# Reordering VectorE's bank sums and low parts against weight splits in a fused two-block network

**Profiler page.** How to read it: one execution, slowest core, us unless ns; L and a number is a source line. 1 busy time by engine, 2 the same in 40 slices (tenths; PEclk the granted TensorE clock), 3 DMA queues, 4 the chain that set the end, 5 groups by cost and what they waited for, 6 DMA issues and landing times.

```text
span 1740.9 us, 24343 instructions
## 1 busy us (share of the span) xinstructions
PE 1729.8 (99%) x9238; PEld 1493.7 (86%) x9238; DVE 1297.3 (75%) x1716; ACT 1020.2 (59%) x1417; POOL 48.9 (3%) x67
## 2 busy tenths in 40 slices
PE   9999999999999999999999999999999999999998
PEld 7888888888888888888889988888888998888887
DVE  7797677665877686756669787688777967588776
ACT  6675547454666655644555765755556656465544
POOL 1000000000000000000000000000000330000000
PEclk9999999999999999999999999999999999999999
DMA  9756655565765566565666554556567635355653
GB/s 317 205 156 187 182 159 155 172 192 186 240 194 158 170 182 174 151 182 171 186 199 194 183 192 158 190 175 202 184 193 233 188 127 181 124 165 187 194 184 113
DMA packets 210915, 317.10 MB, mean 182 GB/s; under 512 B 11824, under 2 KB 112816, under 8 KB 210288
## 3 DMA queue, kind: packets, MB, share of 16 engines
q1 hardware_dynamic: 208384, 303.70, 56.8%
q0 software_dynamic: 2416, 11.86, 1.9%
HBM read 314.47 MB, written 1.05 MB: 181 GB/s over the span
## 4 chain that ended last, share of the span: by engine, by line
PE 95%; DVE 2%; ACT 1%; DMA 1%; issue 1%; SPq 0%; DVEq 0%; ACTq 0%
PE bank L1736 52%; PE bank L1801 13%; PE bank L1854 9%; PE bank L1861 5%; PE bank L1768 3%; PE bank L2229 3%; PE bank L2284 2%; PE bank L1873 1%; PE bank L1887 1%; DVE weights_lo L1085 1%; PE bank L2146 1%; PE bank L2164 1%; PE bank L1834 1%; PE bank L1895 0%; PE bank L2070 0%
## 5 line engine op out<-in xcount | busy, mean ns | idle before, releaser
L1085 DVE TENSOR_TENSOR weights_lo<-weights_raw,weights_hi 128x1024 fp32r<-128x1024 f32 x560 | 669.4, 1234 | 230.8 <-ACT weights_hi L591 225.5
L591 ACT ACTIVATE weights_hi<-weights_raw 128x1024 fp32r<-128x1024 f32 x559 | 575.9, 1056 | 401.8 <-DMA weights_raw<-in_w_in_dram 181.3
L1736 PE MATMUL bank<-weights_hi,h_parts 128*128 128x512 f32 x1856 | 566.8, 391 | 0.3 <-DVE h_parts L1517 0.2
L1736 PEld LDWEIGHTS bank<-weights_hi,h_parts 128*128 128x128 f32 x1856 | 348.0, 188 | 73.3 <-DVE h_parts L1517 0.6
L1736 PE MATMUL bank<-weights_lo,h_parts 128*128 128x512 f32 x928 | 347.5, 389 | 0.0
L1736 PE MATMUL bank<-weights_hi,arena_parts 128*128 128x512 f32 x928 | 269.9, 390 | 0.0
L1736 PEld LDWEIGHTS bank<-weights_lo,h_parts 128*128 128x128 f32 x928 | 174.3, 188 | 35.5
L1736 PEld LDWEIGHTS bank<-weights_hi,arena_parts 128*128 128x128 f32 x928 | 173.6, 188 | 35.4
L1854 PE MATMUL bank<-h_parts,weights_hi 128*128 128x512 f32 x736 | 175.7, 391 | 0.5 <-DVE arena L1139 0.5
L1139 DVE TENSOR_REDUCE arena<-bank 128x256 f32<-128x512 f32 x172 | 118.6, 690 | 59.1 <-PE bank L1861 34.6
L1854 PEld LDWEIGHTS bank<-h_parts,weights_hi 128*128 128x128 f32 x736 | 135.7, 188 | 27.8 <-DVE arena L1139 1.2
(11 more groups left out here) (316 smaller groups left out, 1727.2 us busy)
## 6 DMA issues: line engine op xcount, KB each, us to landing
weights_raw<-in_w_in_dram SPq DMA_DIRECT2D x224, 512.0 KB, 3.7
weights_raw<-in_f_w_up_dram SPq DMA_DIRECT2D x96, 512.0 KB, 4.5
weights_raw<-in_f_w_down_dram SPq DMA_DIRECT2D x48, 512.0 KB, 4.0
weights_raw<-in_w_up_dram SPq DMA_DIRECT2D x40, 512.0 KB, 3.6
weights_raw<-in_c_w_pw_dram SPq DMA_DIRECT2D x24, 512.0 KB, 3.7
weights_raw<-in_ab_w_in_dram SPq DMA_DIRECT2D x20, 512.0 KB, 3.7
weights_raw<-in_w_out_dram SPq DMA_DIRECT2D x16, 512.0 KB, 3.6
weights_raw<-in_xa_wk_dram SPq DMA_DIRECT2D x16, 512.0 KB, 3.7
```

The source lines that it names most:

```text
L591: nc.scalar.activation(w_hi[:, q % SPLIT, 0:w], raw[:, n % RAW, 0:w], ACT.Copy).then_inc(hi_done, 1)
L1085: tt(w_lo[:, n % RAW, 0:w], raw[:, n % RAW, 0:w], w_hi[:, q % SPLIT, 0:w].bitcast(F32), ALU.subtract)\
L1736: return mm(bs[t][:, :], sp_[:, 2 * u + kk, t * P:(t + 1) * P], wp[:, kk, :], start=first and u == us[0] and kk == 0 and n == 0, stop=last ...
```

**Starting point.**

| what | value |
|---|---|
| median of 3 runs | 1742.79 us (1742.63 to 1744.27) |
| the profiled execution's own time | 1742.71 us |
| span in the profile | 1740.9 us |
| TensorE matmul (PE) busy | 1729.8 us, 99% |
| TensorE weight load (PEld) busy | 1493.7 us, 86% |
| VectorE (DVE) busy | 1297.3 us, 75% |
| ScalarE (ACT) busy | 1020.2 us, 59% |
| L1085, splits' low parts, x560 | 669.4 us, 1234 ns each |
| L1139, bank sums, x172 | 118.6 us, 690 ns each |
| chain that ended last | PE 95%, DVE 2%, ACT 1%, DMA 1%, issue 1% |

**Computes.**

```python
def hybrid_layer(x, mem, ...):
    h = rms_norm(x, norm_pre)
    proj = h @ w_in
    (sb_q, sb_k, sb_v, sb_z, ml_q, ml_k, ...) = jnp.split(proj, split_points, axis=-1)
    y_sb = flat(stick_breaking(heads(sb_q), heads(sb_k), heads(sb_v)))
    q_ml = jax.nn.silu(causal_conv(ml_q, conv_q))
    ...

def mixer_ab(x, ...):
    ...
    y_a = jax.nn.gelu(z_gate) * rg_lru(xr, w_gx, b_gx, w_ga, b_ga, lam)   # rg_lru ends in a scan over the tokens
    y_b = multi_scale_pool(z_pool, w_pool, b_pool, pool_scale)
    return jnp.concatenate([y_a, y_b], axis=-1) @ w_out

def conv_ffn(x, norm, w_up, dw_w, dw_b, w_down):
    h = rms_norm_2(x, norm) @ w_up
    g = causal_dwconv(h[..., :D_FF], dw_w, dw_b)      # 3 taps
    u = h[..., D_FF:]
    return (jax.nn.gelu(g) * u) @ w_down
```

**Modification.** Three places in VectorE's program change their order; no instruction is added or taken away, and no other engine's program is edited.

```diff
@@ layer(l), stick-breaking heads and mLSTM query @@
                     link(tt(e, e, con(C_LKM, TRI), ALU.mult), f"sblk{h}")
+                    if h == 2:
+                        all_of(feat(9), "mlq", (0, 1), 4)
...
-                all_of(feat(9), "mlq", range(4), 4)
+                all_of(feat(9), "mlq", (2, 3), 4)
@@ AB, low parts of the scanned rows @@
+            up_to(min(SC.split_at("ya1hi"), VC.split + 1))
             for n in range(2):
-                dve.wait_ge(act_done, after_act(f"ya{n}hi"))
+                dve.wait_ge(act_done, SC.at(f"ya{n}hi"))
                 link(tt(h_lo[:, 4 * n:4 * n + 4, :], feat(10 + n), h_hi[:, 4 * n:4 * n + 4, :].bitcast(F32), ALU.subtract), f"ya{n}lo")
@@ ffn(l), gate sums of block j @@
-                            both(sums[:, f, :], f"g{j}", f)
+                            both(sums[:, f, :], f"g{j}", f, 2 if j and i == 0 else None)
```

**Estimate beforehand.** The prediction took TensorE to bound the kernel, busy 1729.8 of 1740.9 us. It summed 1742.8 + 4.9 (feed-forward stalls) - 0.8 (attention and scan edits) = 1746.9 us, range 1742.3 to 1749.0.

**Outcome.** About level: a run takes 0.17% more time than it did.

| | before | changed |
|---|---|---|
| median of 18 runs each | 1743.04 us (1741.72 to 1744.8) | 1745.88 us (1745.21 to 1747.16) |
| ratio, 95% interval | | 1.0017 [1.001, 1.0024] |
| span of the profiled execution | 1740.9 us | 1744.5 us |
| chain that ended last | PE 95%, DVE 2% | PE 89%, DVE 7% |

A forecast was written before the change was run, and what follows sets the result against it.

The forecast's parts named there:

- The cause: Feed-forward blocks 2 to 5: four splits pushed behind the first two sums delay the second pair; TensorE stalls anew.
- Its size: Feed-forward blocks 2 to 5, two feed-forwards: eight new TensorE stalls of about 0.6 us each, +4.9 us in all.
- The chain: VectorE's sums, splits and taps in blocks 2 to 5: from about 1190.7 to near 1202.5; TensorE wants banks at 1201.88.
- Block 1: Feed-forward block 1, VectorE saturated: first stall goes, but the second pair's sums end at the same time; nothing gained.
- The two other edits: Attention and scan: the awaited instruction goes ahead of work needed later, saving about 0.4 us each, 0.8 us together.
- The rival: Feed-forward blocks 2 to 5: the eight new stalls don't appear, removed waits are kept, block 1's included; 1740.5 us.
- three places: TensorE waits for VectorE: feed-forward banks 1.2 us, scan's low part 0.6 us, mLSTM query sums a few tenths.

**Why the prediction was right.**

The forecast was 1746.9 us, 4.1 us or about 0.2% slower; measured were 1745.88 us against 1743.04 us, 2.8 us or 0.17% slower. The direction and the cause came out as forecast, the size at some two thirds. The outcome held likeliest, slower by over 0.2% (0.54), didn't come; 0.17% belongs to "within 0.2%", which had a chance of 0.40.

- **The cause, right.** The forecast said that the new feed-forward order would push four more low-part splits of weights between two pairs of bank sums, so that the second pair would come too late for TensorE in blocks 2 to 5 of each feed-forward's 0 to 5. This is the main cause: with that one line put back the kernel took 1742.31 us against 1742.49 us before (ratio 1.0001 [0.9992, 1.001]), and with that line as the only change 1746.89 us, 4.4 us slower (ratio 1.0026 [1.0015, 1.0036]). With four splits instead of two let through ahead of the first sums, the loss was gone (1742.32 us).
- **Its size, near.** Forecast were 0.6 us in each of eight blocks, 4.9 us. The traces show TensorE's loads 0.5 us late in each, and 2.15 us lost in each feed-forward, 4.3 us for two. The medians show 1.5 us less than that. About 0.4 us of it is what the scan edit gave back; the cause of the rest isn't shown, and it is within the noise, as the interval of the measured difference is 1.7 to 4.2 us. The chain was read from durations of single rows: the second pair was to end near 1202.5 us and ended at 1201.67 us in a trace in which TensorE ran 0.66 us earlier, thus near 1202.3.
- **Block 1, right.** The forecast was that VectorE is saturated there, so that removing TensorE's first wait only lengthens the second. Two waits of 0.44 and 0.15 us became one of 0.67 us, and the block took as long as before.
- **The two other edits, too small to see in the time.** The forecast took 0.8 us off for them, 0.4 us for each. The scan edit's share is in the traces: from TensorE's first load on the scanned rows to the low weights of the next unit it is 4.11 us before (1020.79 to 1024.90), 3.73 us after (1020.58 to 1024.31) and 4.04 us with the feed-forward edit alone, so this edit saves 0.3 to 0.4 us, as forecast. The attention edit's share isn't shown: the wait of 0.3 us that it was to remove was also absent from the trace of a kernel without the edit, where the sums ended earlier against TensorE. In the time of the whole kernel the two edits together are not measurable (ratio 1.0001).
- **The rival, answered.** The way to "not slower" was that the four splits would fit after the sums with half a microsecond to spare. They didn't fit; they overran by that half. (With the 0.3 us that the trace lists for the wait behind the mLSTM query, this rival's sum is 1740.7 us rather than 1740.5.)
- **A word too wide.** The forecast spoke of three places where TensorE waits for VectorE. They are the three that the change touches. The trace has others, such as 1.3 us for low parts of weights and 1.2 us behind one instruction of VectorE at L1201, and both stand unchanged in the changed kernel.

TensorE's clock played no part in the result: in the changed kernel, the stretches with the waits of 0.46 and 0.67 us show a granted clock of 1.00. It did in the most extreme variant, which let no split through ahead of the first sums and so put six more splits instead of four between the two pairs (1776.69 us): in each of the eight blocks TensorE stood without a matmul for 2.63 us, the granted clock fell to 0.50 (1.2 GHz) less than 1 us after the matmuls had begun again, and the 16 loads behind the gap took 5.10 us instead of 3.51 us. The Trainium skill, "TensorE: Matmul & The Clock Gate", Part 1, tells of the same two levels and that lack of activity brings the lower one; this trace agrees, with 0.50 and 1.00 in its rows.

The order matters as it does because VectorE takes its instructions as written. In block 2 of the changed kernel's first feed-forward the matmuls into the second pair's banks ended near 1195.9 us, but the sums started at 1200.26 us, behind the taps and splits written ahead of them; all six traces show these sums behind those splits. The Trainium skill, the same page, section "Architectural detail: the array is 16× 32×32, not 1× 128×128", says that VectorE's queue is strictly first in, first out; the traces agree.

**What to carry to other kernels.**

Putting an urgent instruction ahead of work for later is free only if that work isn't due right behind it, as the four splits were here: follow the pushed-back work to the next urgent instruction and add up the rows in between. Work done ahead of a wait, in time that is idle anyway, is the cheapest; here two splits more ahead of the wait removed the whole loss (1742.32 us against 1742.49 us before). An engine with idle time in its profile, as VectorE with 74% busy, can still set the end, in the one stretch where its order makes it late.

**What the runs showed of the hardware.**

The longest waits cost more than their length. In the changed kernel, waits of 0.46 to 0.67 us left TensorE's granted clock at 1.00 and cost their length. In the kernel that let no split through ahead of the first sums, with gaps of 2.63 us between matmuls, all eight groups behind them ran part of their loads at the lower level and took 1.59 us longer, over half of the wait again: 12.7 of the 34 us by which that kernel (1776.69 us) was slower than before (1742.49 us).
